# Casting reused weight blocks DRAM to DRAM ahead of use, and loading only the bf16 copy

**Profiler page.** How to read it: one execution, slowest core, us unless ns; L and a number is a source line. 1 busy time by engine, 2 the same in 40 slices (tenths; PEclk the granted TensorE clock), 3 DMA queues, 4 the chain that set the end, 5 groups by cost and what they waited for, 6 DMA issues and landing times.

```text
span 4842.7 us, 67752 instructions; the slowest of 8 cores (4814.6 to 4842.7 us)
## 1 busy us (share of the span) xinstructions
PE 3266.2 (67%) x18478; PEld 1683.0 (35%) x18478; DVE 2086.3 (43%) x3696; ACT 1573.8 (32%) x3396; POOL 1959.3 (40%) x3171
## 2 busy tenths in 40 slices
PE   4564676566966679467875669567775669567754
PEld 2233333233423344234432334234332334234422
DVE  5363341464425542464525542364525543264331
ACT  3242141342414333242413423243423423143321
POOL 2453233543344433544334423553335433543431
PEclk9776798788978789678887789778887889778876
DMA  8436668113331134213331134212341134213556
GB/s 168 101 79 123 150 159 208 57 53 118 119 113 62 59 125 157 70 45 116 116 131 56 50 121 155 94 40 93 126 148 49 50 121 135 96 49 106 170 166 225
DMA packets 151149, 530.18 MB, mean 109 GB/s; under 512 B 17840, under 2 KB 24368, under 8 KB 150400
## 3 DMA queue, kind: packets, MB, share of 16 engines
q1 hardware_dynamic: 135088, 470.73, 29.1%
q0 software_dynamic: 15696, 55.12, 7.3%
HBM read 502.37 MB, written 78.54 MB: 120 GB/s over the span
## 4 chain that ended last, share of the span: by engine, by line
PE 45%; DVE 19%; issue 12%; POOL 10%; DMA 8%; ACT 4%; DVEq 1%; POOLq 0%; SPq 0%; ACTq 0%
PE bank L563 20%; PE bank L702 8%; DVE acc L1139 6%; PE bank L592 5%; PE bank L654 5%; POOL psc L1420 4%; DMA wsl<-wt 3%; PE bank L682 2%; DVE Mg L1223 2%; DVE xT L1152 2%; POOL rg L1358 2%; DMA wsl<-wb 2%; DVE yz L1257 1%; DVE ybf L1243 1%; DMA yp<-xr 1%
## 5 line engine op out<-in xcount | busy, mean ns | idle before, releaser
L563 PE MATMUL bank<-uT,wsl 128*128 128x512 bf16 (+1 forms) x4032 | 1056.5, 420 | 125.5 <-DVE acs L1094 112.4
L1139 DVE SCALAR_TENSOR_TENSOR acc<-pb,cwb,acc 128x512 f32<-128x512 bf16 (+1 forms) x864 | 689.4, 800 | 410.9 <-ACT acc L807 242.6
L563 PEld LDWEIGHTS bank<-uT,wsl 128*128 128x128 bf16 x4032 | 414.4, 112 | 664.4 <-issue 401.4
L563 PE MATMUL bank<-pmv,wsl 128*128 128x512 bf16 (+1 forms) x2304 | 488.1, 367 | 56.8 <-DVE pmv L1068 22.4
L702 PE MATMUL bank<-wsl,hdn 128*128 128x512 bf16 (+1 forms) x2112 | 468.5, 383 | 25.0 <-DMA wsl<-wt 17.2
L1495 POOL TENSOR_TENSOR hdn<-rl 128x512 bf16<-128x512 bf16 (+1 forms) x288 | 301.1, 1048 | 353.6 <-ACT rl L938 353.3
L1178 DVE SCALAR_TENSOR_TENSOR pmv<-psc,pp 128x512 bf16<-128x512 f32 (+1 forms) x72 | 52.1, 723 | 796.8 <-POOL psc L1420 796.8
L1461 POOL TENSOR_TENSOR yz<-ybf,zs 128x256 bf16<-128x256 bf16 (+1 forms) x264 | 176.3, 668 | 506.4 <-DVE ybf L1243 492.0
L604 PE MATMUL bank<-CT,BT 128*128 128x128 bf16 (+1 forms) x264 | 60.9, 231 | 443.7 <-DVE Mg L1223 416.7
L1448 POOL TENSOR_TENSOR hst<-hst,cdB 128x256 f32<-128x256 f32 x264 | 205.1, 777 | 351.0 <-ACT hbf L876 234.2
L563 PEld LDWEIGHTS bank<-pmv,wsl 128*128 128x128 bf16 x2304 | 210.2, 101 | 307.2 <-issue 91.0
(11 more groups left out here) (159 smaller groups left out, 5355.5 us busy)
## 6 DMA issues: line engine op xcount, KB each, us to landing
wsl<-wb SPq DMA_DIRECT2D x640, 512.0 KB, 3.6
wsl<-wt POOLq DMA_DIRECT2D x104, 512.0 KB, 8.3
wb<-wsl SPq DMA_DIRECT2D x80, 512.0 KB, 5.6
xr<-xp SPq DMA_DIRECT2D x64, 512.0 KB, 5.4
yp<-xr SPq DMA_DIRECT2D x64, 512.0 KB, 5.1
xr<-yp SPq DMA_DIRECT2D x32, 512.0 KB, 5.7
wsl<-wb SPq DMA_DIRECT2D x32, 128.0 KB, 2.7
hTp<-hst SPq DMA_DIRECT2D x1, 1024.0 KB, 4.2
```

Source lines behind the costliest of these rows:

```text
L563: mm = nc.tensor.matmul(ps[:, 0:TT], lhsT=W[:, kc, cc * 128:(cc + 1) * 128], rhs=rhs[:, 0:TT], start=(kc == 0), stop=(kc == 7))
L1139: nc.vector.scalar_tensor_tensor(out=p.acc[k % 3][:, 0:TT], in0=p.Pb[k % 3][:, kk:kk + TT], scalar=p.cwb[:, c * 4 + kk:c * 4 + kk + 1], in ...
```

**Old kernel.**

| | us |
|---|---|
| median of 3 runs | 4854.52 (4845.66 to 4869.43) |
| the profiled execution | 4843.76, span 4842.7 |
| PE busy | 3266.2 (67%) |
| DVE busy | 2086.3 (43%) |
| POOL busy | 1959.3 (40%) |
| ACT busy | 1573.8 (32%) |
| packets of the software queue (casts) | 55.12 MB, 7.3% of 16 engines |
| packets of the hardware queue (other loads and stores) | 470.73 MB, 29.1% of 16 engines |

**Reference program.**

```python
mod = (jax.nn.silu(c) @ w_ada + b_ada)[:, None, :]
sh1, sc1, gt1, sh2, sc2, gt2 = jnp.split(mod, 6, axis=-1)
u = rms_norm(x, g_pre_mix) * (1 + sc1) + sh1
z, xbc, dt_raw, p, gates = jnp.split(u @ w_in, [...], axis=-1)
# conv, SSD scan in chunks, gated group norm -> yg; pooling branch -> pm
y_ssd = (yg * g_ssd_norm) @ w_ssd_out
y_pool = grouped(pm, w_pool_group) * pool_scale
mix = (gate_ssd * y_ssd + gate_pool * y_pool) @ w_o
x = x + gt1 * rms_norm(mix, g_post_mix)
v = rms_norm(x, g_pre_mlp) * (1 + sc2) + sh2
x = x + gt2 * rms_norm(jnp.square(jax.nn.relu(v @ w_up)) @ w_down, g_post_mlp)
```

**Modification.** Only A and so blocks are still "first" blocks that are cast into an SBUF slot. Every other block is cast from `wt` to `wb`, both in DRAM, by a DMA that GpSimd issues when it reaches the block 12 places before it in the list; the first use, too, then loads `wb`. The store after the first use falls away for these blocks. Up to 16 such casts can be under way, each with its own semaphore.

```diff
@@ lay_order
-            p.wfirst.append(name not in seen)
+            p.wfirst.append(name not in seen and name[0] in ("A", "so"))
+            if name not in seen and name[0] not in ("A", "so"):
+                p.cord.append((len(p.wseq) - 1, name))
@@ sync_program, weights
             if not p.wfirst[k]:
                 slot_free(p, sp, k)
-                f = p.wfirsts[name]
                 nk, ncol = BLOCKS[name][2], BLOCKS[name][4]
-                sp.wait_ge(*at("st_w%d" % (f % NW), f))
+                if name[0] == "so":
+                    f = p.wfirsts[name]
+                    sp.wait_ge(*at("st_w%d" % (f % NW), f))
+                else:
+                    sp.wait_ge(*at("d_cast%d" % (p.ci[name] % NCAST), name))
                 nc.sync.dma_start(out=p.wsl[k % NW][:, 0:nk * ncol], in_=p.wb[PLACE[name], :, 0:nk * ncol]).then_inc(*tick("d_w%d" % (k % NW), k, 16))
@@ gpsimd_program
+    def ahead(i):
+
+        while state["cast"] < len(p.cord) and p.cord[state["cast"]][0] <= i + AHEAD:
+            c = state["cast"]
+            name = p.cord[c][1]
+            nk, ncol = BLOCKS[name][2], BLOCKS[name][4]
+            if c >= NCAST:
+                gp_.wait_ge(*at("d_cast%d" % (c % NCAST), p.cord[c - NCAST][1]))
+            nc.gpsimd.dma_start(out=p.wb[PLACE[name], :, 0:nk * ncol], in_=p.wt_d[PLACE[name], :, 0:nk * ncol]).then_inc(*tick("d_cast%d" % (c % NCAST), name, 16))
+            state["cast"] += 1
@@ gpsimd_program, end of weights(i)
+        ahead(i)
```

More of the change, by code:

```diff
@@ L27 @@
 NP = 1
+NCAST = 16
+AHEAD = 12
 NR = 2
@@ L257, in lay_order @@
 def lay_order(p):
-    p.wseq, p.wfirst, p.wat = [], [], {}
+    p.wseq, p.wfirst, p.wat, p.cord = [], [], {}, []
     p.xord, p.thord, p.xrord = [], [], []
@@ L305, in lay_order @@
     p.wfirsts = {name: i for i, name in enumerate(p.wseq) if p.wfirst[i]}
+    p.ci = {name: c for c, (i, name) in enumerate(p.cord)}
 def slot_free(p, line, i):
@@ L1309, in gpsimd_program @@
     at, tick = p.at, p.tick
-    state = {"issued": 0}
+    state = {"issued": 0, "cast": 0}
+    def ahead(i):
[7 more added lines that the diff above has]
+            state["cast"] += 1
     def weights(i):
```

**After the run.** The edit cost 1.8% of the run time.

| | before | after |
|---|---|---|
| first three runs before, ten after | 4854.52 | 4996.03 |
| ratio, with 95% interval | | 1.018 (1.0157 to 1.0203) |
| span of the profiled execution, slowest core | 4842.7 | 4925.4 |

The change makes the kernel 1.8% slower, some 87 us by the ratio. I forecast 4872 us, 18 us more than before.

What follows compares the result with a forecast made beforehand. Only the first pass was to change, its waits rather than its DMA work; PE limits the later passes. Start +34, so +4 and gains of -20 gave +18 us, so 4872 us, expected between 4840 and 4912.

Steps and rivals of the forecast that it cites:

- The DMA work stays about equal.: First pass: a cast into SBUF plus a store becomes a cast into DRAM plus a load, so only waiting can move.
- Start, +34 us forecast: Start of first pass: casts queued ahead put A 7 back about 24 us, later x loads some 10 us more.
- so, +4 us forecast: so stretch of first pass (61 us, DMA at 0.68): casts of o get between the so loads, 4 us more.
- o, U and N, -20 us forecast: First pass: at most 9 us in U and N, most of 8.7 us before o, a few us of store waits.
- The 8.7 us ahead of the o blocks: Ahead of the o blocks in the first pass: a wait of 8.7 us that mostly goes.
- The rival: DRAM-to-DRAM casts take some 5 us, start costs 50 us, later gain 10 us: 4900 us; no separate chance given.

**Why the prediction was wrong.**

**The main cause.** The change made the kernel 1.8% slower because the casts in DRAM load the DMA engines in two stretches of the first pass that already waited for them, and because a cast from DRAM to DRAM with a load behind it keeps these engines busy longer than a cast into SBUF with a store behind it. At the start, it is the number of casts: 13 full ones for later blocks, in place of three, were issued ahead of D1, with the engines busy at 0.90, and D1 came 55 us later; with casts only 4 blocks ahead instead of 12, it came 16 us later. In the stretch from so to the end of N, which took 373 instead of 332 us on one core, the number is the same and it is what a block costs: undoing the change for the o, U and N blocks alone brought the stretch back to 335 us and the ratio from 1.018 to 1.009. Over the first pass of that core the two queues took 509 us of all 16 engines before and 587 us after, 77 us more, and the pass ended 98 us later. The sum does not set the end by itself: with the casts of o, U and N moved into the scan it was 629 us, and the pass ended 43 us earlier than with the change as it is.

**"The DMA work stays about equal."** This step failed: it left out of the sum the higher price of a block in both stretches. I had counted transfers, one cast and one bf16 transfer either way. But a cast into SBUF touches HBM once, with 1.05 MB read, and its store once, with 0.52 MB written; a cast in DRAM touches it with 1.05 MB read and 0.52 MB written, and the load behind it reads 0.52 MB more: 2.1 instead of 1.6 MB of HBM traffic a block. The page shows exactly this, 540.70 instead of 502.37 MB read. I took 3.4 us a cast from the kernel before; a cast in DRAM took 4.5 us where the casts had been moved into the scan, and 3.8 to 4.0 us in U and N.

That the HBM is what limits is an inference. From 705 to 865 us the kernel after moved 3 x 12.58 + 12.97 = 50.7 MB to or from HBM on one core, 317 GB/s (a cast's packets are counted by the bytes written, and three times those pass HBM). The Trainium skill, DMA: Bandwidth & Descriptors, section on specifications, puts the limit of one core's HBM traffic at about 358 GB/s with two cores on a stack. The trace agrees so far that 317 GB/s is close below it with the DMA engines busy at 0.86. But with the casts moved into the scan the same count gives (3 x 23.96 + 10.79) / 287 us = 288 GB/s, also at 0.86, and there a cast cost the most, 4.5 us. No run here changed how many cores share the HBM, so it is not shown that this limit, and not something within the engines, made the casts longer.

**Start, +34 us forecast, +55 us measured.** Casts queued ahead of A blocks 4 to 7, and x loads issued behind SyncE's new waits, were the right mechanisms, and each was too small: A 7 came 34 us later (24 forecast), and from there to D1 another 21 us were lost (10 forecast), since the x tiles took 29.5 us beside the casts. The forecast charged seven casts of 3.4 us to A 7; ahead of D1 there were 13 of them where there had been three, so ten more, and each took longer. That the two delays are one shortage, and not two to be mended singly, I had not seen: with the casts held until A 7 was issued, A 7 was back at 34.5 us and D1 still at 105.6; with the x loads issued first D1 was at 104.1. With a short lead at the start D1 came early, at 65 to 70 us, and then the X blocks behind it waited for their casts, or the stretch from so to N took longer.

**so, +4 us forecast, +12 us measured** to the first matmul of o. The mechanism, casts of later blocks among the so loads, is borne out: with the change undone for o, U and N, from the first matmul of so to the first of o took 64.1 us, as against 76.2 us with the change and 63.8 us before it. The amount was thrice as large; the chain there has stores of the so blocks, which landed in 12.0 us in the median, against 6.6 us for stores from so to N before.

**o, U and N, -20 us forecast, +29 us measured.** This sign was wrong. I read DMA at 0.85 busy as room. The 8.7 us ahead of the o blocks were the length of a cast load in the chain, not a wait of that length: PE sat idle only 3.4 us for weights of the o blocks before the change, and 16.5 us on the same core after it. Waits for stores did vanish, but the loads that stood in for them came to wait longer: a load from the scratch took 16.6 us in the median from issue to landing, and 16 to 27 us in the pieces of the chain, where a calm one takes 4.0 us. The length of the lead is not the trouble there: with a lead of 4 the stretch was no shorter. With the casts moved into the scan, where the DMA engines had been busy at 0.31, it fell by 92.5 us, while the part from D1 to the end of the scan grew by 52 us.

**The rival** that I had named, casts in DRAM taking some 5 us instead of 3.4, was the right mechanism for the price, and its 50 us at the start came near the measured 55; its outcome, 4900 us, was too small, since it was worked out for the start alone and left a gain of 10 us behind it. With 0.40 on slower by over 0.5% the chance was too low for a kernel whose DMA engines were busy at 0.81 from 0 to 130 us and at 0.85 in U and N already.

**What stays open.** Large packets as against small ones are not the cause: with the rows of the scratch padded apart the packets were as small as before the change, and the loads no faster (17.7 us against 16.1 on the same core). How the higher price of a cast in DRAM divides between HBM traffic and the engines' own work was not measured. Nor is it shown that the price alone makes the late stretch slow: the engines were busy at 0.72 over it and at 0.86 in its slowest part, not all the time. A load is issued only when one of four slots falls free, and it may wait behind a burst of casts; no run had more slots. A lead of 4 at the start, which had A 8 at 444.7 instead of 477.2 us, was never run together with o, U and N as before.

**What to carry to other kernels.**

Count DMA work by what each side of a transfer touches: here the detour through DRAM added an HBM read of 38.33 MB, though the number and size of the transfers stayed nearly the same. Where the DMA engines are nearly full, as at 0.90 in the start of this kernel, fetching further ahead has nothing to hide behind; it takes time from what is needed next. Look for a stretch with idle DMA engines, and check that what is moved there does not fill it: in this kernel 92 us gained late cost 52 us in the scan.

**What the runs showed of the hardware.**

A DMA whose two DRAM sides were contiguous was laid out in 32 packets a block of 512 KB written, one between DRAM and SBUF in 144, and a padding of the rows of the destination brought 144 back; a cast in U and N took 4.0 us of all engines either way on the same core, and the x tiles beside the large packets landed in 27.9 us instead of 20.8 us in the median. Moving 36 casts into a stretch with DMA busy at 0.31 filled it to 0.86 and cost PE there 31 us of its work in the same window (135.43 against 166.50 us busy).
